# A split-float32 decoder trunk: order of contraction blocks inside the products that follow a norm or an FFN third, and order of weight rounding and norm tiles

### What is the reference?

```python
for layer in range(DEPTH):                       # DEPTH = 2
    h = _rmsnorm(x, norm_mix[layer])
    x = x + mixer(h, ...)                        # layer 0: attention and pooling, w_in_a, w_out_a
                                                 # layer 1: gated DeltaNet,       w_in_c, w_out_c
    h = _rmsnorm(x, norm_ffn[layer])
    x = x + (silu(h @ wg) * (h @ wu)) @ wd       # D_MODEL = 1024, FFN_HIDDEN = 2816
y = _rmsnorm(x, norm_final)
```

### Which lines change?

In a product with `ready`, PE takes all blocks but the last of all three thirds, and then the last block of each third. The first product of the DeltaNet input projection takes the first halves of its three thirds and then the second halves. In the output projections and in the FFN's last down part, ScalarE rounds the weights of product n + 2 as soon as product n is done, ahead of product n's norm tile (before: the weights of n + 1, ahead of it, and so those of n + 2 behind it), and VectorE adds the finished product to the stream ahead of its weight subtraction. In the last down part only the 6 blocks in use are rounded and subtracted.

```diff
# PE, product
-                for part, (w, x, ready) in enumerate(((w_hi, xh, hi_at), (w_hi, xl, lo_at), (w_lo, xh, None))):
+                thirds = ((w_hi, xh, hi_at), (w_hi, xl, lo_at), (w_lo, xh, None))
+                late = kt - 1 if hi_at else kt
+                runs = [(part, range(late)) for part in range(3)] + [(part, range(late, kt)) for part in range(3)]
+                for part, ks in runs:
+                    w, x, ready = thirds[part]
                     if part == 2:
                         pe.wait_ge(w_lo_made, n + 1)
-                    for k in range(kt):
+                    for k in ks:
...
# PE, first product of the DeltaNet input projection
-            for j in range(6):
+            for j in (0, 2, 4, 1, 3, 5):
                 product_sixth(N_IN_C, 0, j)
...
# ScalarE, convert
-                nc.scalar.activation(w_hi[:, slot], w_raw[:, slot], ACT.Copy).then_inc(w_hi_made, 1)
+                nc.scalar.activation(w_hi[:, slot, 0:kt * P], w_raw[:, slot, 0:kt * P], ACT.Copy).then_inc(w_hi_made, 1)
...
# ScalarE, ffn: the last down part (the loop of the other two is as before)
+                        convert(base + 1, 1, base // 2, kt)
+                        with act.Fori(0, KD // 2 - 1) as i:
+                            for s in range(2):
+                                convert(base + 2 * i + s + 2, s, base // 2 + i + 1, kt)
+                                norm_tile(k + 1, 2 * i + s, s, acc_read, base + 2 * i + s + 1)
+                        if base + KD < N_ALL:
+                            convert(base + KD, 0, (base + KD) // 2)
                         for s in range(2):
-                            norm_tile(k + 1, 2 * i + s, s, acc_read, base + 2 * i + s + 1)
+                            norm_tile(k + 1, KD - 2 + s, s, acc_read, base + KD - 1 + s)
...
# ScalarE, output projection of the attention layer
-                if n:
-                    convert(N_OUT_A + n + 1, (n + 1) % 2, (N_OUT_A + n + 1) // 2)
+                if n < KD - 1:
+                    convert(N_OUT_A + n + 2, n % 2, (N_OUT_A + n + 2) // 2)
                 norm_tile(1, n, n % 2, acc_read, N_OUT_A + n + 1)
...
# ScalarE, output projection of the DeltaNet layer
-                    if s or not isinstance(i, int):
-                        convert(n + 1, 1 - s, N_OUT_C // 2 + i + s)
+                    if s < more:
+                        convert(n + 2, s, N_OUT_C // 2 + i + 1)
                     norm_tile(3, 2 * i + s, s, acc_read, n + 1)
...
# VectorE, ffn: the last down part
+                        convert(base + 1, 1, kt)
+                        with dve.Fori(0, KD // 2 - 1) as i:
+                            for s in range(2):
+                                add_to_stream(base + 2 * i + s, 2 * i + s, s)
+                                convert(base + 2 * i + s + 2, s, kt)
+                                norm_tile(k + 1, 2 * i + s)
...
# VectorE, the two output projections, likewise
-                if n:
-                    convert(N_OUT_A + n + 1, (n + 1) % 2)
                 add_to_stream(N_OUT_A + n, n, n % 2)
+                if n < KD - 1:
+                    convert(N_OUT_A + n + 2, n % 2)
                 norm_tile(1, n)
```

More of the change, by code:

```diff
@@ L1044, in product_sixth @@
             def product_sixth(n, slot, j):
+                first = isinstance(n, int) and n == N_IN_C
                 if j == 0:
@@ L1052, in product_sixth @@
                 for k in range(4 * (j % 2), 4 * (j % 2) + 4):
-                    if isinstance(n, int) and n == N_IN_C and j < 4:
+                    if first and j < 4:
                         pe.wait_ge(*normed(2)["hi_at" if j < 2 else "lo_at"](k))
@@ L1471, in _, with convert @@
         def _(act):
-            def convert(n, slot, turn):
+            def convert(n, slot, turn, kt=KD):
                 act.wait_ge(w_loaded[slot], 16 * turn + 16)
@@ L1523, in ffn @@
                     g_base += kt
-                    def down(i, last):
-                        for s in range(2):
[L1527 to L1540, removed]
-                            norm_tile(k + 1, 2 * i + s, s, acc_read, base + 2 * i + s + 1)
+                    if part < 2:
+                        with act.Fori(0, KD // 2) as i:
+                            for s in range(2):
+                                convert(base + 2 * i + s + 1, 1 - s, base // 2 + i + s)
+                    else:
+                        convert(base + 1, 1, base // 2, kt)
[5 more added lines that the diff above has]
+                            convert(base + KD, 0, (base + KD) // 2)
+                        for s in range(2):
+                            norm_tile(k + 1, KD - 2 + s, s, acc_read, base + KD - 1 + s)
                     base += KD
@@ L1852, in _, with out @@
             gate_hi_on(7)
-            def out(i):
+            def out(i, more):
                 for s in range(2):
                     n = N_OUT_C + 2 * i + s
-                    if s or not isinstance(i, int):
-                        convert(n + 1, 1 - s, N_OUT_C // 2 + i + s)
+                    if s < more:
+                        convert(n + 2, s, N_OUT_C // 2 + i + 1)
                     norm_tile(3, 2 * i + s, s, acc_read, n + 1)
-            out(0)
-            with act.Fori(1, KD // 2) as i:
-                out(i)
+            out(0, 2)
+            with act.Fori(1, KD // 2 - 1) as i:
+                out(i, 2)
+            out(KD // 2 - 1, 1)
             ffn(3, N_FFN1, FT)
@@ L1884, in _, with convert @@
         def _(dve):
-            def convert(n, slot):
+            def convert(n, slot, kt=KD):
                 dve.wait_ge(w_hi_made, n + 1)
-                nc.vector.tensor_tensor(w_lo[:, slot], w_raw[:, slot], w_hi[:, slot].bitcast(F32), ALU.subtract).then_inc(w_lo_made, 1)
+                nc.vector.tensor_tensor(w_lo[:, slot, 0:kt * P], w_raw[:, slot, 0:kt * P], w_hi[:, slot, 0:kt * P].bitcast(F32),
+                                        ALU.subtract).then_inc(w_lo_made, 1)
             def norm_tile(k, m, x_sem=None, x_at=None):
@@ L1929, in ffn @@
                     g_base += kt
-                    with dve.Fori(0, KD // 2 - 1) as i:
-                        for s in range(2):
[L1932 to L1942, removed]
+                    if part < 2:
+                        with dve.Fori(0, KD // 2) as i:
+                            for s in range(2):
+                                convert(base + 2 * i + s + 1, 1 - s)
+                                add_to_stream(base + 2 * i + s, 2 * i + s, s)
+                    else:
+                        convert(base + 1, 1, kt)
+                        with dve.Fori(0, KD // 2 - 1) as i:
+                            for s in range(2):
+                                add_to_stream(base + 2 * i + s, 2 * i + s, s)
+                                convert(base + 2 * i + s + 2, s, kt)
+                                norm_tile(k + 1, 2 * i + s)
+                        for s in range(2):
+                            add_to_stream(base + KD - 2 + s, KD - 2 + s, s)
+                            if s == 0 and base + KD < N_ALL:
+                                convert(base + KD, 0)
+                            norm_tile(k + 1, KD - 2 + s)
                     base += KD
@@ L2519, in new_samples, with out @@
                                                         aux[:, 0:2].rearrange("p a t -> p (a t)"), ALU.add))
-            def out(i):
+            def out(i, more):
                 for s in range(2):
-                    if s or not isinstance(i, int):
-                        convert(N_OUT_C + 2 * i + s + 1, 1 - s)
                     add_to_stream(N_OUT_C + 2 * i + s, 2 * i + s, s)
+                    if s < more:
+                        convert(N_OUT_C + 2 * i + s + 2, s)
                     norm_tile(3, 2 * i + s)
-            out(0)
+            out(0, 2)
             new_samples()
-            with dve.Fori(1, KD // 2) as i:
-                out(i)
+            with dve.Fori(1, KD // 2 - 1) as i:
+                out(i, 2)
+            out(KD // 2 - 1, 1)
             ffn(3, N_FFN1, FT)
```

### What does the profiler show before the change?

How to read it: one execution, slowest core, us unless ns; L and a number is a source line. 1 busy time by engine, 2 the same in 40 slices (tenths; PEclk the granted TensorE clock), 3 DMA queues, 4 the chain that set the end, 5 groups by cost and what they waited for, 6 DMA issues and landing times.

```text
span 1490.2 us, 29605 instructions
## 1 busy us (share of the span) xinstructions
PE 1433.7 (96%) x11476; PEld 1387.1 (93%) x11476; DVE 809.9 (54%) x1323; ACT 576.5 (39%) x1001; POOL 194.1 (13%) x192
## 2 busy tenths in 40 slices
PE   6999999999999999998999999999999999999997
PEld 5997889999999999997998888899999999999997
DVE  5576545444344334576777877766644434443443
ACT  4213224322122222446676666665442212222234
POOL 4600002200000000112322222230210000000002
PEclk8999999999999999999999999999999999999999
DMA  5563224653455333222122221233332323232322
GB/s 178 131 157 86 54 69 127 207 187 109 151 173 171 97 86 93 74 72 57 36 70 74 70 62 48 55 88 85 103 98 84 99 86 97 85 99 85 88 78 90
DMA packets 241366, 147.52 MB, mean 99 GB/s; under 512 B 5884, under 2 KB 238865, under 8 KB 240868
## 3 DMA queue, kind: packets, MB, share of 16 engines
q1 hardware_dynamic: 239376, 140.61, 32.7%
q0 software_dynamic: 1584, 5.70, 1.2%
q10 hardware_dynamic: 332, 0.24, 0.1%
HBM read 137.35 MB, written 26.36 MB: 110 GB/s over the span
## 4 chain that ended last, share of the span: by engine, by line
PE 85%; DVE 8%; issue 3%; ACT 2%; DMA 1%; SPq 0%; DVEq 0%; ACTq 0%
PE acc L738 58%; PE acc L1056 9%; DVE y L2254 2%; PE acc L870 1%; PE aux L919 1%; PE aux L1173 1%; PE aux L1201 1%; PE aux L947 1%; PE aux L1210 1%; PE aux L1178 1%; DVE w_lo L1888 1%; DVE h_lo L1895 1%; PE acc L983 1%; PE acc L984 1%; PE aux L1203 1%
## 5 line engine op out<-in xcount | busy, mean ns | idle before, releaser
L1888 DVE TENSOR_TENSOR w_lo<-w_raw,w_hi 128x1024 fp32r<-128x1024 f32 x200 | 261.8, 1309 | 124.7 <-ACT w_hi L1477 118.2
L1477 ACT ACTIVATE w_hi<-w_raw 128x1024 fp32r<-128x1024 f32 x200 | 209.8, 1049 | 211.9 <-PE acc L738 186.9
L738 PE MATMUL acc<-h_hi,w_hi 128*128 128x260 f32 x1600 | 211.6, 284 | 4.9 <-ACT h_hi L1489 4.0
L738 PE MATMUL acc<-h_lo,w_hi 128*128 128x260 f32 x1600 | 210.3, 284 | 0.7 <-DVE h_lo L1895 0.7
L738 PE MATMUL acc<-h_hi,w_lo 128*128 128x260 f32 x1600 | 208.5, 283 | 0.0
L738 PEld LDWEIGHTS acc<-h_hi,w_hi 128*128 128x128 f32 x1600 | 199.6, 189 | 6.8 <-ACT h_hi L1489 5.2
L738 PEld LDWEIGHTS acc<-h_lo,w_hi 128*128 128x128 f32 x1600 | 200.1, 190 | 1.5 <-DVE h_lo L1895 1.5
L738 PEld LDWEIGHTS acc<-h_hi,w_lo 128*128 128x128 f32 x1600 | 199.2, 189 | 0.0
L2558 POOL TENSOR_TENSOR ssum<-ssum,sq 128x520 f32<-128x520 f32 x40 | 56.2, 1405 | 823.7 <-issue 708.2
L738 PE MATMUL acc<-g_hi,w_hi 128*128 128x260 f32 x896 | 119.3, 284 | 7.7 <-ACT g_hi L1516 5.0
L738 PEld LDWEIGHTS acc<-g_hi,w_hi 128*128 128x128 f32 x896 | 111.6, 188 | 10.3 <-ACT g_hi L1516 6.3
(11 more groups left out here) (421 smaller groups left out, 1982.3 us busy)
## 6 DMA issues: line engine op xcount, KB each, us to landing
w_raw<-in_w_ffn_gate SPq DMA_DIRECT2D x44, 512.0 KB, 3.8
w_raw<-in_w_ffn_up SPq DMA_DIRECT2D x44, 512.0 KB, 3.8
w_raw<-in_w_ffn_down SPq DMA_DIRECT2D x32, 512.0 KB, 3.8
w_raw<-in_w_in_c SPq DMA_DIRECT2D x32, 512.0 KB, 4.1
w_raw<-in_w_in_a SPq DMA_DIRECT2D x16, 512.0 KB, 5.9
w_raw<-in_w_ffn_down SPq DMA_DIRECT2D x16, 384.0 KB, 3.4
w_raw<-in_w_out_a SPq DMA_DIRECT2D x8, 512.0 KB, 4.3
s_in<-in_state_gdn SPq DMA_DIRECT2D x8, 512.0 KB, 4.3
```

The costliest lines, as they stand in the source:

```text
L738: last = nc.tensor.matmul(acc[:, 2 * slot + b, 0:TH], w[:, slot, k * P:(k + 1) * P], x[:, k, b * TH:(b + 1) * TH], start=part == 0 and k == 0,
L1477: nc.scalar.activation(w_hi[:, slot], w_raw[:, slot], ACT.Copy).then_inc(w_hi_made, 1)
L1888: nc.vector.tensor_tensor(w_lo[:, slot], w_raw[:, slot], w_hi[:, slot].bitcast(F32), ALU.subtract).then_inc(w_lo_made, 1)
```

### How long did it take before?

| what | value |
|---|---|
| median of 3 runs | 1491.82 us (1491.81 to 1492.68) |
| span of the profiled execution | 1490.2 us |
| PE busy | 1433.7 us, 96% |
| DVE (VectorE) busy | 809.9 us, 54% |
| ACT (ScalarE) busy | 576.5 us, 39% |
| granted TensorE clock, mean | 0.986 |
| chain that ended last | PE 85%, DVE 8%, issue 3%, ACT 2% |
| line of the chain with the most | `product`'s matmul, L738: 58% |

### What was expected?

PE was taken to bound the kernel, busy 1433.7 of 1490.2 us. The terms 5.0 + 0.7 + 0.6 + 0.3 = 6.6 us off 1491.8 gave 1485.2, stated as 1485.5 us, range 1484.0 to 1488.6.

### Faster or slower?

Change in run time: -0.81%.

The kernel takes 1481.53 us after the change (median of 4 runs, 1481.44 to 1482.10) against 1492.24 us before, measured beside it: 10.7 us less, a ratio of 0.9919 with a 95% interval of 0.9904 to 0.9934. The span of the profiled execution fell from 1490.2 to 1479.6 us.

What follows compares the result with a forecast made beforehand.

Steps and rivals of the forecast that it cites:

- the six entries into the FFN's down stages: Entry into six down stages: PE waits 5.0 us in all for g_hi's last tile; the largest term, all expected back.
- I expect all 5.0 us back: At the down-stage entries, work pulled ahead, an estimated 2.4 to 3.4 us, covers the longest wait, 1.2 us.
- The late w_hi (rounded weights) in the first FFN's last part: First FFN's last part: rounding ahead of the norm tile starts earlier and is shorter, about 0.7 us gained.
- the total of 2.6 us of w_hi waits: PE's waits for late w_hi over the kernel, 2.6 us in all, taken as the second term.
- The DeltaNet output projection: Longest single wait, 1.3 us, behind a weight transfer; earlier release may give half of it, 0.6 us.
- The waits for h_hi (the rounded operand): All h_hi waits look like 4.0 us, but only 0.3 us was counted as gain.
- 3.8 us of h_hi wait at the first product: At the first product norm tiles set the pace, and the work left behind the last hardly shrinks.
- DeltaNet's new input order: DeltaNet input: the new order meets no wait and gives nothing.
- The danger that was named, norm tiles behind the rounding: Rounding first delays releases of w_raw and last h_hi: 0.5 us at some 20 products, 10 us cost, about 1495 us.

### Why was the prediction right in direction and too small?

The forecast was 6.6 us off, 1485.5 us with a range down to 1484.0; the kernel took 1481.53 us, 10.7 us off. The main cause of the gain was foreseen: PE no longer stops for the last hidden tile at the six entries into the FFN's down stages. With the new block order on PE alone (1486.44 us against 1493.09 us) exactly these entries gave 6.4 us net, the largest part of the gain. What failed is the sizing: two terms were too small and two were left out.

- The six entries, forecast at 5.0 us, gave 6.4. The step that failed is "I expect all 5.0 us back": it took the idle time of PE's matmul rows for the price of a stop. With a smaller stop put back at each entry (1485.02 us), six stops cost 3.8 us where their rows show 2.2, so 0.26 us of each is not in the row. At one of these entries 0.16 us went because the matmul before the stop is drawn as busy while the next one could have started, and 0.10 us because the first pair behind it runs slower. PE's weight-load rows of the kernel before showed 6.3 us for the same six waits, nearly the true price, and 3.4 us with the smaller stop.
  In the Trainium skill, the page Perfetto Trace Analysis, section Tensor Engine Instruction (MATMUL, LD_WEIGHTS), says that the end of a TensorE instruction is an estimate from its size and no observation. This trace agrees: matmuls are drawn 0.28 us long but start every 0.12 us.
- The late w_hi (rounded weights) in the first FFN's last part, forecast at 0.7 us, gave 1.83. The step that failed is the same reading: the forecast stayed close to the three short waits that PE's rows show there.

```profile
PE acc L738 <- ACT w_hi L1477: 0.5, 3, 0.2
```

It was a ring through ScalarE and VectorE with a turn of 4.76 us beside 4.3 us of PE's work. So 0.41 to 0.46 us were lost at each of three products whose rows show 0.18 us at most, and about 0.3 us at the products before and behind them, whose rows show none. With the new order of rounding and norm alone (1487.47 us) this stretch gained 1.79 us, and with all 8 blocks rounded in the new order (1479.78 us) it kept 1.83, so it was the order. The ring's subtraction took 1.66 us beside GpSimd's sum and 1.23 us without it; whether the ring without that overlap would have kept PE's pace wasn't tried.
- The third product of the attention layer's output projection was left out of the sum and gave 1.01 us. The forecast had the total of 2.6 us of w_hi waits and gave reasons for two places; the third place, one wait of 0.8 us at 223 us, was in the trace and wasn't followed up. With the new order of rounding and norm alone the 1.01 us are there; with the new block order alone they are not.
- A pause of ScalarE in DeltaNet was left out too and gave 1.25 us. ScalarE stood still for 2.9 us at 880 us in both kernels with its old program, while packets of program code were moved, and in none of the four with the new one. The forecast had no step that would have removed it: this part of the gain is luck, and why the pause went stays open.

Smaller points. The DeltaNet output projection was forecast at 0.6 us by an earlier release of the weight transfer, and gave 0.30; with the smaller stop put back, in the same code, it gave -0.07. That release didn't come: the transfer stands behind a state store in its queue, the store waits for VectorE's sum of the state, and VectorE now does one more weight subtraction before that sum. The stop is still 1.3 us long. The waits for h_hi (the rounded operand), forecast at 0.3 us, gave about 0.7 at the two FFN's first products, again more than the 0.2 us that their rows leave beside the first product. That 3.8 us of h_hi wait at the first product could not be won was right: the start and first product gained 0.17 us. That DeltaNet's new input order gives nothing was right: from its first matmul at 642.8 us to 667.8 us PE gained 0.03 us on the kernel before. The danger that was named, norm tiles behind the rounding, didn't come: no new wait for h_hi or w_hi stands in the trace.

The edited stretches add up to 6.4 + 1.8 + 1.0 + 0.3 + 0.7 = 10.2 us, and ScalarE's pause makes it 11.5. The granted clock moved the rest: in DeltaNet it gave 1.06 + 0.37 - 0.65 = 0.8 us, and in the final part it took 1.66 us, 0.50 where the kernel before had 1.00. So the 10.65 us of the two spans is close to the edited stretches' sum because these parts nearly cancel in this execution.

### What carries over to other kernels?

Price a stop of PE by the starts of the matmuls around it, from the last start before it to the second start behind it, less the normal step; the idle time of the matmul row left out 0.26 us of each stop here, which matters most where many small stops repeat. When one row gives a total of several waits, go to each of them before the sum is made. Where two engines feed each other in turn, add up one turn of the ring and hold it against the bottleneck's period: moving the step that the other engine waits for ahead of one that nobody waits for yet breaks the ring without taking any work away. Before what is left over is put down to the clock, look for idle time of the other engines that nothing released: here 1.25 us of it was ScalarE's.

### What did the runs show of the hardware?

The granted clock moved the time of stretches that no edit touched by as much as some of the edits did: one half-clock stretch less in the attention gave 1.67 us, and one that fell on the final transposes took 1.66 us. Both came shortly behind a wait of PE. Before the one in the attention, at 206.54 us, PE had waited 1.90 us for a transfer, which the kernel before's timeline shows; before the one in the final part it had waited 2.1 us for the last norm tile.

```profile
205.13 0.40 PE L983 MATMUL acc<-prod,dec_px 128*64 128x128 f32 x2 [1.90 <-DMA prod<-z_tok]
```

A wait alone didn't decide it: with all 8 blocks rounded in the new order PE waited 1.84 us at the same work of the attention and kept a granted clock of 1.00. In the Trainium skill, the page TensorE: Matmul & The Clock Gate, section What's actually happening, says that the gate watches PE's activity on a clock of its own that doesn't start with the kernel, so that where a change of clock lands varies from run to run. The runs here fit that: kernels with the same code in DeltaNet and at the end have the half-clock stretches at different work.

VectorE's subtraction of 128x1024 weights took 1.66 to 1.69 us where it overlapped 0.57 to 0.61 us of GpSimd's sum in the first FFN's last part, and 1.21 to 1.23 us in the 149 places of the kernel before where nothing of GpSimd overlapped it.
